# The gate/up projection of a decoder layer by seven block products instead of eight

## What was changed

Gate and up weights of one hidden tile, as a matrix of 2048 x 256, are taken as four blocks (B11, B12 for the upper 1024 rows, gate and up; B21, B22 for the lower). The normalised input is likewise four blocks: two halves of the model width by two halves of 256 tokens. Seven products of sums of blocks are made in place of eight products of blocks (Strassen's scheme in Winograd's form), each with 1024 rows and 256 tokens moving. The seven sums of the input are made once and kept, split, in `S_hi` and `S_lo`. Four sums of the weights are made by GpSimd for each half of a product's rows, in `tb` and in place in `raw`. The results are combined from seven banks by VectorE and GpSimd, with two copies on ScalarE. The groups are now 11 of 4 hidden tiles, the `raw` ring of the FFN has 8 buffers, and the scaling of the tokens (`h2c`) moves from GpSimd to VectorE. The core of the diff:

```diff
-FG = 4
-FPG = FT // FG
+FPG = 4
+FG = FT // FPG
...
 O_UNITS = 4 * KT
-GU_UNITS = 2 * KT // D_KT
+KP = KT // 2
+HT = SEQ // 2
+NP = 7
+GU_UNITS = 2 * NP
 DN_UNITS = 4 * FPG
-F_UNITS = FPG * GU_UNITS + DN_UNITS
+GU_END = FPG * GU_UNITS
+F_UNITS = GU_END + DN_UNITS
...
+        S_hi = sb("S_hi", [P, NP, KP, HT], F32R)
+        S_lo = sb("S_lo", [P, NP, KP, HT], F32R)
+
+        shift = ctx.enter_context(ExitStack())
+        sx = sb("sx", [P, 2, 8, HT], stack=shift)
+        h2c = sb("h2c", [P, 4, SEQ], stack=shift)
+        shift.close()
+
         act_hi = sb("act_hi", [P, FPG, SEQ], F32R)
         act_lo = sb("act_lo", [P, FPG, SEQ], F32R)
+        tb = [sb(f"tb{i}", [P, UNIT]) for i in range(2)]
         gs = sb("gs", [P, SEQ])
...
+        def gu_unit(f, q, i):
+
+            return f * GU_UNITS + q * NP + i
+
...
+        def source(c):
+
+            if c >= GU_END:
+                return raw[(c - GU_END) % FRING]
+            q, i = (c % GU_UNITS) // NP, c % NP
+            return (raw[4 * q + B11], raw[4 * q + B21], raw[4 * q + B22], tb[0], raw[4 * q + B12], tb[1], tb[0])[i]
+
...
+        def ffn_hi(e, g, c):
+
+            if c >= F_UNITS:
+                g, c = g + 1, c - F_UNITS
+            source_wait(e, g, c)
+            e.wait_ge(unit_used, U_FFN + g * F_UNITS + c - RING + 1)
+            e.activation(whi[c % RING][:, :], source(c)[:, :], ACT.Copy).then_inc(hi_made, 1)
+
+        def ffn_lo(e, g, c):
+
+            if c >= F_UNITS:
+                g, c = g + 1, c - F_UNITS
+            e.wait_ge(hi_made, U_FFN + g * F_UNITS + c + 1)
+            e.tensor_tensor(wlo[c % RING][:, :], source(c)[:, :], whi[c % RING][:, :], ALU.subtract).then_inc(lo_made, 1)
 
...
+            def quad_free(u0, f, q, quad):
+
+                sp.wait_ge(f_in[4 * q + quad], 16)
+                sp.wait_ge(lo_made, u0 + gu_unit(f, q, (P6, P4, P7, P5)[quad]) + 1)
...
             with sp.Fori(0, FG) as g:
-                with sp.Fori(0, FPG) as f:
-                    u0 = U_FFN + g * F_UNITS + f * GU_UNITS
-                    for j in range(GU_UNITS):
-                        c, q = j // 4, j % 4
-                        src = wgu[:, D_KT * q:D_KT * (q + 1), bass.ds((g * FPG + f) * P + c * FF, P)]
-                        load(u0, j, raw[j % RING][:, :].rearrange("p (k n) -> p k n", k=D_KT), src)
-                u0 = U_FFN + g * F_UNITS + FPG * GU_UNITS
+                u0 = U_FFN + g * F_UNITS
+                for f in range(FPG):
+                    for q in range(2):
+                        for quad in range(4):
+                            slot = 4 * q + quad
+                            k0 = D_KT * q + (KP if quad in (B21, B22) else 0)
+                            col = (g * FPG + f) * P + (FF if quad in (B12, B22) else 0)
+                            src = wgu[:, k0:k0 + D_KT, bass.ds(col, P)]
+                            if f == 0:
+                                sp.wait_ge(lo_made, value(sp, u0 + (slot - 3 if slot < RING else slot - 7)))
+                            else:
+                                quad_free(u0, f - 1, q, quad)
+                            sp.dma_start(raw[slot][:, :].rearrange("p (k n) -> p k n", k=D_KT), src).then_inc(f_in[slot], 16)
                 for j in range(DN_UNITS):
                     c, k = j // FPG, j % FPG
                     src = wdn[:, bass.ds(g * FPG + k, 1), c * 512:(c + 1) * 512]
-                    load(u0, j, raw[j % RING][:, :].rearrange("p (k n) -> p k n", k=1), src)
+                    if j < FRING:
+                        quad_free(u0, FPG - 1, j // 4, j % 4)
+                    else:
+                        sp.wait_ge(lo_made, value(sp, u0 + GU_END + j - FRING + 1))
+                    sp.dma_start(raw[j % FRING][:, :].rearrange("p (k n) -> p k n", k=1), src).then_inc(f_in[j % FRING], 16)
             for c in range(4):
                 for t in range(TT_N):
...
-            for k in range(KT):
-                pe.wait_ge(h2, k + 1)
-                if k >= 8:
-                    pe.wait_ge(h2lo, k - 7)
-                for t in range(TT_N):
-                    o = turn(bank[k % 8][:, t * P:(t + 1) * P], h2c[:, k % 4, t * P:(t + 1) * P])
-                o.then_inc(turned2, 1)
-            pe.wait_ge(h2lo, KT)
+            for j in range(KP):
+                for n in range(2):
+                    b = bank[(2 * j + n) % 8]
+                    pe.wait_ge(h2, 2 * j + n + 1)
+                    if j >= 4:
+                        pe.wait_ge(x_copied, 2 * (j - 4) + n + 1)
+                    for t in range(TT_N):
+                        o = turn(b[:, t * P:(t + 1) * P], h2c[:, (2 * j + n) % 4, t * P:(t + 1) * P])
+                    o.then_inc(turned2, 1)
+
+            def product_free(g, f, i):
+
+                F = g * FPG + f - 1
+                if i == P1:
+                    pe.wait_ge(p_copied, 2 * F + 1)
+                elif i == P5:
+                    pe.wait_ge(p_copied, 2 * F + 2)
+                else:
+                    pe.wait_ge(comb, 6 * F + {P2: C_11, P3: C_V, P7: C_W, P6: C_U3, P4: C_21}[i])
 
             def ffn_group(g):
-                with pe.Fori(0, FPG) as f:
-                    u0 = U_FFN + g * F_UNITS + f * GU_UNITS
-                    F = g * FPG + f
-
-
-                    pe.wait_ge(res, 16 + 16 * g)
-                    for j in range(GU_UNITS):
-                        c, q = j // 4, j % 4
-                        pe.wait_ge(lo_made, u0 + j + 1)
-                        for kk in range(D_KT):
-                            k, w = D_KT * q + kk, slice(kk * P, (kk + 1) * P)
-                            hi, lo = whi[j % RING][:, w], wlo[j % RING][:, w]
-                            o = split3(bank[c][:, :], ((hi, in_hi[:, k]), (hi, in_lo[:, k]), (lo, in_hi[:, k])),
-                                       k == 0, k == KT - 1)
-                        o.then_inc(unit_used, 1)
-                u0 = U_FFN + g * F_UNITS + FPG * GU_UNITS
+                u0 = U_FFN + g * F_UNITS
+                for f in range(FPG):
+                    for q in range(2):
+                        if f == 0:
+                            pe.wait_ge(s_lo_made, 4 * (q + 1))
+                        for i in range(NP):
+                            c = gu_unit(f, q, i)
+                            pe.wait_ge(lo_made, u0 + c + 1)
+                            if q == 0 and f == 0:
+                                pe.wait_ge(x_copied, 8 + i + 1)
+                                pe.wait_ge(res, 16 * g + 8 + i + 1)
+                            elif q == 0:
+                                product_free(g, f, i)
+                            for kk in range(D_KT):
+                                k, w = D_KT * q + kk, slice(kk * P, (kk + 1) * P)
+                                hi, lo = whi[c % RING][:, w], wlo[c % RING][:, w]
+                                o = split3(bank[i][:, 0:HT], ((hi, S_hi[:, i, k]), (hi, S_lo[:, i, k]), (lo, S_hi[:, i, k])),
+                                           k == 0, k == KP - 1)
+                            o.then_inc(unit_used, 1)
                 for c in range(4):
                     for k in range(FPG):
                         j = c * FPG + k
-                        pe.wait_ge(lo_made, u0 + j + 1)
+                        pe.wait_ge(lo_made, u0 + GU_END + j + 1)
                         if c == 0:
                             pe.wait_ge(actlo, g * FPG + k + 1)
                         for t in range(TT_N):
+                            if k == 0 and c < 2:
+                                i = 4 * c + t
+                                if i < NP:
+                                    product_free(g, FPG, i)
+                                else:
+                                    pe.wait_ge(res, 16 * g + 16)
                             if k == 0 and c >= 2:
                                 pe.wait_ge(res, 16 + 16 * g + 4 * (c - 2) + t + 1)
                             s_ = slice(t * P, (t + 1) * P)
                             hi, lo = whi[j % RING][:, :], wlo[j % RING][:, :]
-                            o = split3(bank[4 * ((c + 1) % 2) + t][:, :],
+                            o = split3(bank[4 * (c % 2) + t][:, :],
                                        ((act_hi[:, k, s_], hi), (act_hi[:, k, s_], lo), (act_lo[:, k, s_], hi)),
                                        k == 0, k == FPG - 1)
                             if t == TT_N - 1:
@@ -763,7 +873,8 @@
                                (prow2[0:KT], ffn_norm_w[0].rearrange("(c n) -> c n", n=P)),
                                (prow2[KT:KT + 1], delta_out_norm_w), (prow2[KT + 1:KT + 2], attn_out_norm_w)):
                 act.dma_start(dst_, src_).then_inc(small_in, 16)
-            act.dma_start(K[:, :], cst).then_inc(consts_in, 16)
+            act.dma_start(ident, cst[:, C_ID:C_ID + P]).then_inc(consts_in, 16)
+            act.dma_start(K[:, :], cst[:, P:]).then_inc(consts_in, 16)
...
+                ffn_hi(act, 0, c)
+
+            def s_hi(j):
```

(256 more changed lines are left out.)

43 lines of the change are left out of this document (29 added, 14 removed).

## The program it belongs to

```python
h = rms_norm(x, ffn_norm_w[l])
gate, up = jnp.split(h @ w_gate_up[l].astype(h.dtype), 2, axis=-1)
x = x + (jax.nn.silu(gate) * up) @ w_down[l].astype(x.dtype)
```

## Where the time went without the edit

| what | before |
|---|---|
| median of 3 runs (lowest to highest) | 2704.82 us (2704.6 to 2706.18) |
| span of the profiled execution | 2701.7 us |
| PE (TensorE matmul) busy | 2574.5 us, 95%, 12602 instructions |
| PEld (weight loads, overlap PE) busy | 2188.6 us, 81% |
| DVE (VectorE) busy | 1125.6 us, 42% |
| ACT (ScalarE) busy | 828.9 us, 31% |
| POOL (GpSimd) busy | 255.3 us, 9% |
| moved by DMA | 228.73 MB, mean 85 GB/s |
| mean granted TensorE clock | 0.984 of full speed |

### One profiled run, no edit

One profiled execution on the slowest core, in us unless ns is written; L12 is line 12 of the kernel. 1 busy time (PEld: TensorE's weight loads), 2 busy tenths in 40 slices (PEclk: granted clock), 3 DMA queues, 4 the chain that ended last, 5 costly groups with the idle time before them and its releaser, 6 DMA issues.

```text
span 2701.7 us, 36699 instructions
## 1 busy us (share of the span) xinstructions
PE 2574.5 (95%) x12602; PEld 2188.6 (81%) x12602; DVE 1125.6 (42%) x1769; ACT 828.9 (31%) x1497; POOL 255.3 (9%) x235
## 2 busy tenths in 40 slices
PE   4999999999999988898999999999999999999999
PEld 2888979888898877786888888888888888888887
DVE  3546465565646564223333333333333333333333
ACT  3322232323223231224433223432233432222221
POOL 0122223212122320002000000000000000000000
PEclk9999999999999998999999999999999999999999
DMA  3322222222222221432333333333333333333334
GB/s 106 89 65 60 67 56 60 63 66 61 58 66 57 61 66 36 146 96 58 98 97 97 97 94 95 97 97 97 94 91 99 97 97 96 90 99 97 96 97 128
DMA packets 346196, 228.73 MB, mean 85 GB/s; under 512 B 16930, under 2 KB 312228, under 8 KB 344996
## 3 DMA queue, kind: packets, MB, share of 16 engines
q1 hardware_dynamic: 342080, 222.35, 29.8%
q10 hardware_dynamic: 4068, 5.75, 0.6%
HBM read 223.85 MB, written 4.19 MB: 84 GB/s over the span
## 4 chain that ended last, share of the span: by engine, by line
PE 63%; DVE 2%; POOL 1%; DMA 1%; issue 0%; ACT 0%; ACTq 0%; POOLq 0%; DVEq 0%
PE bank L485 61%; PE bank L446 1%; POOL h2c L1373 1%; DMA big<-in_x 1%; DVE big L1270 0%; PE bank L442 0%; DVE wlo L373 0%; ACT gs L938 0%; DVE y L1156 0%; DVE in_lo L1210 0%; PE bank L593 0%; PE bank L603 0%; ACT whi L368 0%; PE bank L602 0%; DVE Q L1092 0%
## 5 line engine op out<-in xcount | busy, mean ns | idle before, releaser
L373 DVE TENSOR_TENSOR wlo<-raw,whi 128x512 fp32r<-128x512 f32 (+1 forms) x848 | 597.6, 709 | 1082.1 <-ACT whi L368 1069.9
L368 ACT ACTIVATE whi<-raw 128x512 fp32r<-128x512 f32 (+1 forms) x848 | 514.8, 613 | 1198.2 <-PE bank L485 1197.7
L485 PE MATMUL bank<-in_hi,whi 128*128 128x512 f32 x1920 | 768.2, 400 | 5.9 <-DVE big L1270 3.8
L485 PE MATMUL bank<-in_hi,wlo 128*128 128x512 f32 x1920 | 751.1, 391 | 0.0
L485 PE MATMUL bank<-in_lo,whi 128*128 128x512 f32 x1920 | 751.0, 391 | 0.0
L485 PEld LDWEIGHTS bank<-in_hi,whi 128*128 128x128 f32 x1920 | 363.1, 189 | 82.4 <-issue 9.3
L485 PEld LDWEIGHTS bank<-in_hi,wlo 128*128 128x128 f32 x1920 | 362.3, 189 | 77.6
L485 PEld LDWEIGHTS bank<-in_lo,whi 128*128 128x128 f32 x1920 | 363.2, 189 | 75.1 <-issue 1.9
L485 PE MATMUL bank<-whi,in_hi 128*128 128x384 f32 (+1 forms) x768 | 285.7, 372 | 11.6 <-DVE wlo L373 9.4
L485 PE MATMUL bank<-wlo,act_hi 128*128 128x512 f32 x704 | 277.4, 394 | 0.0
L485 PE MATMUL bank<-whi,in_lo 128*128 128x384 f32 (+1 forms) x768 | 276.6, 360 | 0.0
(11 more groups left out here) (224 smaller groups left out, 1823.6 us busy)
## 6 DMA issues: line engine op xcount, KB each, us to landing
raw<-in_w_gate_up SPq DMA_DIRECT2D x352, 256.0 KB, 2.9
raw<-in_w_down SPq DMA_DIRECT2D x176, 256.0 KB, 3.1
raw<-in_w_in SPq DMA_DIRECT2D x128, 256.0 KB, 2.8
raw<-in_w_in SPq DMA_DIRECT2D x128, 192.0 KB, 2.7
raw<-in_w_out SPq DMA_DIRECT2D x64, 256.0 KB, 3.1
big<-in_x SPq DMA_DIRECT2D x4, 1024.0 KB, 10.9
big<-in_x ACTq DMA_DIRECT2D x4, 1024.0 KB, 10.1
out<-big SPq DMA_DIRECT2D x16, 256.0 KB, 3.8
```

The source lines that it names most:

```text
L368: e.activation(whi[c % RING][:, 0:n], raw[c % RING][:, 0:n], ACT.Copy).then_inc(hi_made, 1)
L373: e.tensor_tensor(wlo[c % RING][:, 0:n], raw[c % RING][:, 0:n], whi[c % RING][:, 0:n], ALU.subtract).then_inc(lo_made, 1)
L485: o = pe.matmul(dst_, a, b, start=(start and n == 0), stop=(stop and n == 2))
```

## Forecast, written ahead of the run

TensorE was taken to bound the kernel throughout the FFN, by the number and spacing of its matmuls. 2705 - 68 (gate/up) + 12 (transition) + 10 (down entries) = 2659 us, leaned to 2655, range 2600 to 2720.

## Timing with the edit

Run time went down by 0.88%.

The changed kernel takes 2680.65 us (median of 4 runs, 2676.98 to 2683.98) against 2705.5 us before (4 runs, 2704.6 to 2706.27). The ratio is 0.9912, with a 95% interval from 0.9898 to 0.9926: faster by 25 us, or 0.9%.

The account below looks back on a forecast made before the run.

Parts of the forecast that it names:

- the transition: Between output projection and gate/up: making seven input operands, 4 us a pair of tiles, half hidden, adds 12 us of TensorE idle.
- 4 us taken off without a term: Whole kernel: the terms summed to 2659 us, and the forecast leaned slightly lower, to 2655 us.
- Gate/up matmuls: FFN gate/up: 7392 matmuls of 256 columns at about 0.120 us replace 4224 of 512 at 0.226; 887 us, 68 less.
- The helpers fit in the shadow of the matmuls: FFN, per group of columns: about 14 us each of VectorE, ScalarE and GpSimd work fits in 20 us of matmuls.
- Eleven entries into the down projection: Down projection: eleven groups instead of four, a bank waiting for VectorE's sums at each entry, 1 us each; 10 us more.
- The strongest way to slower: Gate/up: 256 columns no longer cover weight load or helpers' latency; 0.135 us a matmul, gate/up 998, kernel 2770 us; slower 0.14.

## Looking back

### Why the prediction was right on the direction and wrong on the size

The changed kernel was to take 2655 us, 50 less than before; it took 2681, 25 less. The main cause of the missing half is the transition, the stretch in which the normalised tokens become operands: it was to cost 12 us more of TensorE's time and cost 41. Four terms made the forecast, and 4 us taken off without a term.

**Gate/up matmuls: forecast -68 us, measured -64, or -71 without the slow start of the first group in both kernels.** The forecast extrapolated the distance of two matmuls from 384 and 512 columns to 0.120 us at 256, and multiplied by 7392: 887 us. In the changed kernel the distance was 0.115 us, so that 7392 of them take 851 us; the ten groups after the first ran at a rate of 887 us for all eleven. The 36 us between were lost at stops that the forecast had not priced: waits for VectorE's sum of products 5 and 3 (15 us of the 19 lie in gate/up), stops for which the profile shows nothing waited for (8 us), and matmuls farther apart right after each stop. The term came out right since two errors in it cancelled, which was luck. An eighth fewer columns would be worth 120 us of 958; 13 us of that went because a matmul of 256 columns costs more than half of one of 512, and 36 in the stops. With the width alone halved, and all eight products kept, the kernel before showed 0.1200 us to the digit and took 2758 us, 55 more; that is the forecast's price, but not the one that the changed kernel paid. Why 256 columns cost 0.120 us in one loop and 0.115 in the other is open.

The Trainium skill, page "TensorE: Matmul & The Clock Gate", section "Back-to-back issue gap", gives for an isolated matmul at full clock a gap of columns / 2.4 + 2.5 ns, an estimate of 109 ns for 256 columns. In this case's traces, where each matmul has a weight load of its own, the distance was 113 to 120 ns.

**The transition: forecast +12 us, measured +34 and 7 more behind it. This is the step that failed, and the main cause of the lost half.** The forecast took the mechanism rightly (seven input operands are to be made before the FFN can start) but sized it from engine rates, 4 us for each of eight pairs of tiles, and took half as hidden behind the first seven units. (How 12 us came of that it does not work out: eight pairs make 32 us, 16 more than the old passes, and half of either is 16 or 8.) A pair took 7.8 us, although no engine was busy for more than 57% of the stretch. VectorE had the scaling of the next pair queued behind the low part of the last, and ScalarE the high part of the last behind the copy of the next; so low part, scaling, transposes, copy, high part and low part ran one after another. With the scaling queued one pair earlier, and the same work, a pair took 5.5 us, and the gap between output projection and gate/up fell from 57.3 to 40.2 us (23.3 before the change); the kernel took 2671 us, less of a gain than the gap's, as later waits grew. With GpSimd's sums of the input left out, a pair still took 7.0 us and the kernel 2675 us, so in that order of the queues the added sums were 0.8 us of a pair. The lower clock, 0.57 in this stretch, was about 0.5 us of it. And nothing was hidden: TensorE's program has all transposes ahead of the first unit, and the splits of the units after the third were queued on VectorE behind the last low part, for which TensorE stood 6.4 us more and then ran about 20 matmuls at the lower clock.

**The helpers fit in the shadow of the matmuls: right for their sum, wrong for the seams.** VectorE's 14 us for each tile's 20 us of matmuls fits its operations at the lengths that they had beside an idle GpSimd. Beside GpSimd's weight sums the split of a loaded block took 1.09 us in the mean and not 0.69: a split that started while a GpSimd instruction ran stood until that was done (348 of 788 splits, 1.43 us in the mean), the others took 0.68 to 0.69. With those sums left out it took 0.72 us, TensorE's wait for VectorE's sum of products 5 and 3 fell from 19.4 to 4.4 us, and the kernel took 2656.7 us, 24 less. That run also spares ScalarE its waits for the sums, so the 24 us are not all shown to be the standing splits. Making only that sum of products earlier in the queue gained nothing (2682 us): the wait passed on to the splits. The forecast had slowed GpSimd for company, but not VectorE.

The Trainium skill, page "GPSIMD Engine Reference", section "1. Specifications", says that GpSimd shares its SBUF interfaces with VectorE, and that this contends with VectorE instructions that have two SBUF inputs. The traces agree, in both directions: besides the splits that stand, a GpSimd sum of 256 columns takes 0.73 us alone and 2.54 us when VectorE's low part of 2.03 us started 0.07 us before it, while VectorE's sum with an operand in PSUM stayed at 0.41 us.

**Eleven entries into the down projection: forecast +10 us, measured +5.** The mechanism was right and the size too large. TensorE waited there for the bank of product 3, as forecast, 0.4 us each and not 1 (eleven at 1 us would be 11; the sum took 10).

Together: -71 + 41 + 5, and 6 us longer in the code ahead, give the 19.5 us by which the profiled spans differ. Ahead of the transition the change moves only buffers and the loading of constants; the five profiled executions with the new placement were 2 to 11 us later there than the two with the old one, and whether the placement does it was not tried. With the forecast's 12 in place of 41, the sum would have been near the forecast. The strongest way to slower, a matmul of 0.135 us because 256 columns no longer cover the weight load, did not come: at full clock and with no wait they lay 0.113 to 0.120 us apart, each with its weight load.

### What to carry to other kernels

Fewer multiplications by narrower matmuls: price the width and the stops before anything else. Here 12.5% fewer columns bought 7.4% of the stage (71 of 958 us): 13 us went into the width, at 0.115 us for 256 columns where 512 cost 0.227, and 36 us into stops of TensorE, since the helpers now had much more to do (between 1300 and 1420 us VectorE was busy 92 of 120 us, and 38 before). In a loop where 256 columns cost 0.120 us, the width alone would have taken 48 of the 120 us.

A pipeline across four in-order queues is sized by writing down each queue's order and following one item round, not by dividing work by rates: if two stages of neighbouring items stand in the wrong order in two queues, the cycle is the sum of all latencies.

And when work is given to GpSimd beside a VectorE that reads two SBUF operands, count the two as taking turns: the one that starts second is done only after the first.

### What the runs showed of the hardware that was not expected

The distance between matmuls of 256 columns at full clock took one of three values, 0.113, 0.118 or 0.120 us, and held it for many units; it changed at places where TensorE had been held up (in the changed kernel, groups differ in it though they run the same code; it shows 0.113 and 0.118). The kernel with the width alone halved, in which TensorE hardly waits, stayed at 0.120 for nearly all of its 8448. What sets it was not tried.

In the second unit of each gate/up group but the first, fourteen matmuls after the group's start, TensorE stood for 0.5 to 1.4 us in which the profile shows nothing that it waited for, 7.9 us in all; the kernel before shows no such stop at its loops, which are shorter in code. That it is the loading of instructions was not shown.
